# Conditioning products in full precision, in four column strips, spread over three stages

**Profiler page.** The page is one execution under the profiler, slowest core; times in us unless marked ns, Lnnn a source line. Parts: engine busy times, 40 slices in busy tenths (PEclk is TensorE's granted clock), DMA queues, the critical chain, the costliest instruction groups (busy, mean ns, idle before and its releaser), DMA issues.

```text
span 2110.8 us, 31339 instructions
## 1 busy us (share of the span) xinstructions
PE 1950.1 (92%) x10712; PEld 1573.7 (75%) x10712; DVE 1557.6 (74%) x2085; ACT 1188.1 (56%) x1350; POOL 35.8 (2%) x65
## 2 busy tenths in 40 slices
PE   5888899897689999989799999999999999999994
PEld 3555566655569999989478888888888888888883
DVE  6767744596545544457699898989989898998984
ACT  3555522343223333343387777777878777787771
POOL 0000000100200000000000000000000000000000
PEclk9999999799999999999799999999999999999996
DMA  9889823202865555434199999999999999999960
GB/s 296 295 298 316 290 93 101 93 1 73 265 203 195 204 200 209 159 124 154 36 330 358 348 348 348 344 352 358 363 343 344 347 362 347 355 356 344 352 260 24
DMA packets 259702, 537.62 MB, mean 255 GB/s; under 512 B 14861, under 2 KB 51957, under 8 KB 259351
## 3 DMA queue, kind: packets, MB, share of 16 engines
q1 hardware_dynamic: 253906, 516.14, 69.6%
q0 software_dynamic: 3504, 17.64, 2.5%
q10 hardware_dynamic: 2196, 2.61, 0.4%
HBM read 533.32 MB, written 11.35 MB: 258 GB/s over the span
## 4 chain that ended last, share of the span: by engine, by line
PE 81%; DVE 8%; SPq 3%; issue 2%; ACT 2%; DMA 1%; POOL 0%; DVEq 0%; ACTq 0%; PEldq 0%
PE ps L2310 15%; PE ps L2274 10%; PE ps L2276 9%; PE ps L2275 9%; PE ps L1695 8%; PE ps L2097 5%; PE ps L2099 5%; PE ps L2098 5%; SPq L579 2%; PE ps L2222 2%; PE ps L1837 1%; PE ps L1839 1%; PE ps L1838 1%; PE ps L2258 1%; DMA ring<-in_w_ada 1%
## 5 line engine op out<-in xcount | busy, mean ns | idle before, releaser
L1635 DVE TENSOR_TENSOR wlo<-ring,whi 128x1024 fp32r<-128x1024 f32 x672 | 800.2, 1223 | 77.5 <-ACT whi L936 46.6
L936 ACT ACTIVATE whi<-ring 128x1024 fp32r<-128x1024 f32 x672 | 711.6, 1063 | 217.2 <-PE ps L2276 129.6
L2274 PE MATMUL ps<-whi,XTh 128*128 128x512 f32 x896 | 355.0, 396 | 3.0 <-DVE wlo L1635 3.0
L2276 PE MATMUL ps<-whi,XTl 128*128 128x512 f32 x896 | 350.3, 391 | 0.0
L2275 PE MATMUL ps<-wlo,XTh 128*128 128x512 f32 x896 | 349.9, 391 | 0.0
L1432 DVE TENSOR_TENSOR flo<-ring,fhi 128x2048 fp32r<-128x2048 f32 x42 | 96.3, 2293 | 134.9 <-ACT fhi L703 134.9
L2276 PEld LDWEIGHTS ps<-whi,XTl 128*128 128x128 f32 x896 | 168.6, 188 | 36.5
L2274 PEld LDWEIGHTS ps<-whi,XTh 128*128 128x128 f32 x896 | 168.6, 188 | 35.9 <-issue 3.4
L2275 PEld LDWEIGHTS ps<-wlo,XTh 128*128 128x128 f32 x896 | 168.8, 188 | 32.1
L703 ACT ACTIVATE fhi<-ring 128x2048 fp32r<-128x2048 f32 x42 | 80.5, 1916 | 164.0 <-PE ps L2099 163.3
L986 DVE TENSOR_TENSOR alo<-ring,ahi 128x2048 fp32r<-128x2048 f32 x48 | 109.3, 2279 | 53.4 <-ACT ahi L696 53.3
(11 more groups left out here) (377 smaller groups left out, 3166.9 us busy)
## 6 DMA issues: line engine op xcount, KB each, us to landing
ring<-in_w_moe_gu SPq DMA_DIRECT2D x224, 1024.0 KB, 7.0
ring<-in_w_moe_down SPq DMA_DIRECT2D x112, 1024.0 KB, 7.1
ring<-in_w_ada SPq DMA_DIRECT2D x48, 1024.0 KB, 8.5
ring<-in_w_ff_gu SPq DMA_DIRECT2D x28, 1024.0 KB, 5.2
ring<-in_cache_cmp_kv SPq DMA_DIRECT2D x128, 128.0 KB, 3.2
ring<-in_w_ff_down SPq DMA_DIRECT2D x14, 1024.0 KB, 5.1
ring<-in_cache_sel_kv SPq DMA_DIRECT2D x96, 128.0 KB, 2.4
ring<-in_w_conv_in SPq DMA_DIRECT2D x12, 1024.0 KB, 5.1
```

Of the source, the lines that this page charges most:

```text
L936: a.activation(whi[:, i % SPLIT, c0:c0 + HALF], ring[:, (T_MOE + i) % RING, c0:c0 + HALF], ACT.Copy).then_inc(s_split_hi, 1)
L1635: v.tensor_tensor(wlo[:, i % SPLIT, c0:c0 + HALF], ring[:, (T_MOE + i) % RING, c0:c0 + HALF], whi[:, i % SPLIT, c0:c0 + HALF].bitcast(F32) ...
L2274: pe.matmul(out, XTh[:, kc, :], hi, start=kc == 0, stop=False)
L2276: ins = pe.matmul(out, XTl[:, kc, :], hi, start=False, stop=kc == 7)
```

**Starting point.**

| | us |
|---|---|
| median of 3 runs | 2111.84 (2109.54 to 2116.13) |
| profiled execution, span | 2110.8 |
| TensorE busy | 1950.1 (92%) |
| VectorE busy | 1557.6 (74%) |
| ScalarE busy | 1188.1 (56%) |

**Reference program.**

```python
cs = jax.nn.silu(c)
for i in range(DEPTH):                                       # DEPTH = 2
    mod = (cs @ p['w_ada'][i] + p['b_ada'][i])[:, None, :]   # w_ada[i] is 1024 x 6144
    sh1, sc1, g1, sh2, sc2, g2 = jnp.split(mod, 6, axis=-1)
    h = _rmsnorm(x, p['g_norm_mix'][i]) * (1 + sc1) + sh1
    ...  # mixer: sparse attention (i = 0) or gated convolution (i = 1)
    x = x + g1 * y
    h = _rmsnorm(x, p['g_norm_ffn'][i]) * (1 + sc2) + sh2
    ...  # feed-forward: dense (i = 0) or 2 of 8 experts (i = 1)
    x = x + g2 * f
```

**Change tried.** The products take the weights as they lie in the ring, in full precision: nothing is split, and the slot is free when TensorE has read it. A tile is now 256 rows by 1024 columns, and the four quarters of its columns go to four strips of 32 output partitions, with 9 conditioning vectors padded to 32 stationary columns. Four tiles make one of the 12 segments (`modT[:, lay, k]`). 8 tiles stay with the cache tiles (`FIRST`), 12 follow products of the projection, 28 stand between products of the feed-forward's first 28 tiles. The projection now waits for `s_ck_ready` ahead of its first product.

```diff
-SPLIT_A = 2
+FIRST = ["a", "c", "a", "c", "a", "c", "c"] * 2 + ["a", "c", "a", "c", "c", "c"] + ["c"] * 4
+ADA_IN_N = range(2, 14)
...
+        csP = keep_ctx.enter_context(nc.sbuf_tensor("csP", [128, DC, 32], F32))
+        modrow = keep_ctx.enter_context(nc.sbuf_tensor("modrow", [128, 256], F32))
...
+        def ada_tile():
+
+            i = len(ada_at)
+            ada_at.append(len(stream))
+            w = A["w_ada"][i // 24][256 * (i % 4):256 * (i % 4) + 256, 1024 * (i // 4 % 6):1024 * (i // 4 % 6) + 1024]
+            stream.append([(0, 128, w.rearrange("(k p) n -> p k n", p=128), 2)])
+
+        for what in FIRST:
+            if what == "a":
+                ada_tile()
+            else:
+                c = len(cmp_at)
+                cmp_at.append(len(stream))
+                stream.append(("page", "cmp", c % 8, c // 8))
...
+            if i in ADA_IN_N:
+                ada_tile()
...
+        for i in range(TILES_F):
+            if 2 <= i < 28 and i % 4 in (2, 3):
+                ada_tile()
+                ada_tile()
...
+            if n in ada_at:
+                freed.append((s_ada_done, ada_at.index(n) + 1))
...
+        MOD_BANK = [0, 1, 6, 7, 6]
...
+            def mod_rows(s):
+
+                a.wait_ge(s_ada_done, 4 * (s + 1))
+                if s:
+                    a.wait_ge(s_mod_turned, s)
+                a.activation(modrow[:].rearrange("p (h n) -> p h n", h=2), mod_out(s), ACT.Copy).then_inc(s_modrow, 1)
...
-            def ada_step(k):
-                if k >= 2:
-                    pe.wait_ge(s_modrow, k - 1)
-                for kc in range(8):
-                    i = 2 * k + kc // 4
-                    if kc % 4 == 0:
-                        pe.wait_ge(s_lo_ready, 2 * (i + 1))
-                    c0 = 512 * (kc % 4)
-                    pe.matmul(ps[0:18, k % 2, :], csHL[:, kc, :], ahi[:, i % SPLIT_A, c0:c0 + 512], start=kc == 0, stop=False)
-                    ins = pe.matmul(ps[0:18, k % 2, :], csHL[:, kc, :], alo[:, i % SPLIT_A, c0:c0 + 512], start=False,
-                                    stop=kc == 7)
-                    if kc % 4 == 3:
-                        ins.then_inc(s_tile_done, 2)
-                if k:
-                    turn_mod(k - 1)
+            def turn_mod(s):
+
+                pe.wait_ge(s_modrow, s + 1)
+                if s:
+                    pe.wait_ge(s_mod_ready, s)
+                for h in range(2):
+                    ins = pe.transpose(mod_in(s)[:, h, :], modrow[:, 128 * h:128 * h + 128], ident)
                 ins.then_inc(s_mod_turned, 1)
+
+            def ada_step(i, pieces=1):
+
+                s, n = i // 4, 256 // pieces
+                wait_tile(pe, ada_at[i])
+                if i % 4 == 0 and s == 4:
+                    pe.wait_ge(s_mod_ready, 3)
+                for kk in range(2):
+                    kc = 2 * (i % 4) + kk
+                    for h in range(pieces):
+                        for j in range(4):
+                            c0 = 256 * j + n * h
+                            out = (mod_out(s)[:, h, :] if pieces == 2 else ps[:, MOD_BANK[s], 0:256])[32 * j:32 * j + 32]
+                            ins = mm(out, csP[:, kc, :], slot(ada_at[i], 2)[:, kk, c0:c0 + n], kc, 8)
+                ins.then_inc(s_ada_done, 1)
...
+            pe.wait_ge(s_ck_ready, 1)
...
+                        if i in (7, 11, 15):
+                            turn_mod(2 + (i - 7) // 4)
+                        if i in ADA_IN_N:
+                            ada_step(8 + ADA_IN_N.index(i))
...
+                if i % 4 == 2:
+                    pe.wait_ge(s_modrow, 6 + j)
+                if j and i % 4 == 0:
+                    pe.wait_ge(s_mod_ready, 5 + j)
...
-                ins.then_inc(s_tile_done, 2)
+                    if k == 3:
+                        ins.then_inc(s_tile_done, 2)
+                    if (i % 4, k) == (0, 3):
+                        if j:
+                            pe.wait_ge(s_ffn_taken, j)
+                        ada_step(20 + 4 * j, 2)
+                        ada_step(21 + 4 * j, 2)
+                    if (i % 4, k) == (1, 1):
+                        ada_step(22 + 4 * j, 2)
+                        ada_step(23 + 4 * j, 2)
+                    if (i % 4, k) == (3, 1):
+                        pe.wait_ge(s_ffn_silu, j + 1)
+                        turn_mod(5 + j)
```

More of the change, by code:

```diff
@@ L44 @@
 SPLIT_F = 2
-SPLIT_A = 2
 TURN_BANK = [3, 4, 5, 7]
-TILES_A = 48
+FIRST = ["a", "c", "a", "c", "a", "c", "c"] * 2 + ["a", "c", "a", "c", "c", "c"] + ["c"] * 4
+ADA_IN_N = range(2, 14)
 TILES_F = 42
 TILES_N = 10
-SPLIT_AT_N = TILES_A
-SPLIT_AT_F = SPLIT_AT_N + TILES_N
+SPLIT_AT_F = TILES_N
 SPLIT_AT_C = SPLIT_AT_F + TILES_F
@@ L59 @@
           ("rowtok", 512), ("rowhead", 16), ("before", 289), ("repn", 128), ("vbdmask", 16), ("earlier", 128),
-          ("ones", 128), ("iota", 128), ("valid", 3), ("eps", 1), ("fold", 9)]
+          ("ones", 128), ("iota", 128), ("valid", 3), ("eps", 1)]
 AT = {}
@@ L130, in trunk @@
         ada_sb("work_place", [128, 17472], F32)
[L131 to L135, removed]
+        ada_sb("attn_place", [128, 9776], F32)
         kraw = ada_sb("kraw", [128, 2, 256], F32)
@@ L138, in trunk @@
         ada_ctx.close()
+        keep_ctx = ExitStack()
+        keep_ctx.enter_context(nc.sbuf_tensor("keep_place", [128, 29296], F32))
+        csP = keep_ctx.enter_context(nc.sbuf_tensor("csP", [128, DC, 32], F32))
+        modrow = keep_ctx.enter_context(nc.sbuf_tensor("modrow", [128, 256], F32))
+        keep_ctx.close()
         nsa_ctx = ExitStack()
@@ L306, in trunk @@
         s_cexp = sem("s_cexp")
-        s_cs_split = sem("s_cs_split")
+        s_cs_ready = sem("s_cs_ready")
         s_csilu = sem("s_csilu")
@@ L312, in trunk @@
         s_x_ready = sem("s_x_ready")
-        s_mod_half = sem("s_mod_half")
+        s_ada_done = sem("s_ada_done")
         s_mod_ready = sem("s_mod_ready")
@@ L448, in pair @@
                 stream.append([(0, 128, quarter(w, 512 * h, c0, 4, width), 4)])
[L450 to L458, removed]
+        ada_at, cmp_at, ffn_at = [], [], []
+        def ada_tile():
[10 more added lines that the diff above has]
+                stream.append(("page", "cmp", c % 8, c // 8))
         T_GATES = len(stream)
         stream.append([(0, 128, quarter(A["w_nsa_in"][0], 0, 2560, 8, 48), 8)])
-        T_NSA = len(stream)
-        for ct in range(5):
-            pair(A["w_nsa_in"][0], ct * 512)
+        nsa_at = []
+        for i in range(2 * TILES_N):
+            if i % 2 == 0:
+                nsa_at.append(len(stream))
+                stream.append([(0, 128, quarter(A["w_nsa_in"][0], 512 * (i // 2 % 2), 512 * (i // 4), 4, 512), 4)])
+            if i in ADA_IN_N:
+                ada_tile()
         T_SEL = len(stream)
@@ L476, in trunk @@
         T_FU = len(stream)
[L477 to L483, removed]
+        for i in range(TILES_F):
+            if 2 <= i < 28 and i % 4 in (2, 3):
+                ada_tile()
+                ada_tile()
+            ffn_at.append(len(stream))
+            if i < 28:
+                w, r0, c0 = A["w_ff_gu"][0], 512 * (i % 2), FF * (i // 2 % 2) + 512 * (i // 4)
+            else:
+                w, r0, c0 = A["w_ff_down"][0], 512 * ((i - 28) % 7), 512 * ((i - 28) // 7)
+            stream.append([(0, 128, quarter(w, r0, c0, 4, 512), 4)])
         T_CI = len(stream)
@@ L508, in trunk @@
         for n in range(T_MOE):
-            if n in ada_at or T_NSA <= n < T_SEL or n >= T_FU:
+            if n in ada_at:
+                freed.append((s_ada_done, ada_at.index(n) + 1))
+            elif n in nsa_at or n >= T_FU:
                 n_split += 1
@@ L528, in slot @@
         def slot(n, kc=4):
-            w = {4: 512, 8: 48}[kc]
+            w = {2: 1024, 4: 512, 8: 48}[kc]
             return ring[:, n % RING, 0:kc * w].rearrange("p (k n) -> p k n", k=kc)
@@ L542, in turned, with mod_out, mod_in @@
             return src if len(dst.shape) == 2 else src.rearrange("p (k n) -> p k n", n=dst.shape[2])
+        MOD_BANK = [0, 1, 6, 7, 6]
+        def mod_out(s):
+            if s < 5:
+                return ps[:, MOD_BANK[s], 0:256].rearrange("p (h n) -> p h n", h=2)
+            return ps[:, 4:6, 288:416]
+        def mod_in(s):
+            if s < 5:
+                return ps[:, MOD_BANK[s], 256:512].rearrange("p (h n) -> p h n", h=2)
+            return ps[:, 0:2, 288:416]
         J_SEL = 64
@@ L688, in _ @@
             a.activation(rowsCe, rowsC, ACT.Exp, scale=-1.0).then_inc(s_cexp, 1)
[L690 to L696, removed]
+            def mod_rows(s):
[3 more added lines that the diff above has]
+                a.activation(modrow[:].rearrange("p (h n) -> p h n", h=2), mod_out(s), ACT.Copy).then_inc(s_modrow, 1)
             def ffn_hi(i):
-                wait_tile(a, T_FU + i)
+                wait_tile(a, ffn_at[i])
                 if i >= SPLIT_F:
                     a.wait_ge(s_tile_done, 2 * (SPLIT_AT_F + i - SPLIT_F + 1))
```

(145 more changed lines are left out.)

**Outcome.** New time over old: 0.9847, so faster.

The kernel after takes 2082.26 us (median of 4 runs, 2077.54 to 2086.75); the kernel before, on the same chip, 2110.69 us. The ratio is 0.9847, 95% interval 0.9818 to 0.9876: faster by 1.5%, less than half of what was forecast, and outside the range.

The account below looks back on a forecast made before the run. Until 270.5 us split conditioning tiles, their products and cache tiles were taken to alternate as the limit, then TensorE in projection and feed-forward; -125 + 18 + 35 = -72 us gave 2040 us, range 2018 to 2068.

Parts of the forecast that it names:

- at 300 GB/s the transfers of the first stage just keep up with TensorE: First stage, four quarters and gates ending near 145 us: transfers at 300 GB/s were claimed to just keep up.
- the term of 125 us: Stage ahead of the projection: with 8 of 48 conditioning tiles left and no splits, about 125 us removed.
- The forecast for TensorE alone: First stage: products start at 36 us, four quarters of 26 us and the gates' 4.6 us end near 145 us.
- Strips of different columns overlap: Conditioning products on TensorE: four strips overlap, so a tile takes about 0.95 us, against eight starts of 0.23 us and two splits.
- The strongest way to a slower kernel: Strips run one after another, 3.5 us a tile, adding 20, 31 and 71 us in three stages; near 2160 us; slower 0.05.
- What the 12 tiles cost in the projection: Projection: 12 tiles, 11 us plus mode changes, turns and the new wait for rotated keys, give back about 18 us.
- What the 28 tiles cost in the feed-forward: Feed-forward: 28 tiles, 27 us plus 14 entries and seven turns, give back about 35 us.

**Why the prediction's direction was right and its size wrong.**

- **Main cause.** The kernel got faster because 40 of the 64 tiles of 1 MB (48 of weights, 16 of cache) left the stage ahead of the projection: its end moved from 270.5 to 189.8 us, 80.7 us, and 48.8 us were given back where the tiles went (2.6 + 15.1 + 31.1); with small differences elsewhere the span fell by 33.9 us. The product's new form alone, with all 48 tiles left in that stage, took 1.0046 (1.0031 to 1.006) of the time before, and the stage itself 239.5 us from its first product where it took 237.7: without the move, dropping the splits gained nothing, at least as long as the queue has its register loads. That the new form made the move cheap is argued and not shown: a tile takes TensorE 1.00 us, eight starts of split products 0.23 us apart are 1.84, and no run moved tiles in the split form.
- **The step that failed** is the sentence that at 300 GB/s the transfers of the first stage just keep up with TensorE, and with it the term of 125 us that this stage was to lose; it lost 80.7, and 76.0 counted from the first conditioning product. The step priced cache pages by their bytes. A cache tile costs the issuing queue eight register loads of page numbers, 4.6 us, and eight issues, 4.0 us, against 0.43 us for a weight tile of the same size. Sixteen of them are some 138 us of the queue's time (16 x 8.6), where the forecast gave the stage 109 us from its first product. TensorE waited 29.6 us for pages while the transfer engines were 0.42 to 0.67 busy, and at the lower clock after these waits its rows took about 15 us longer. With the 128 loads left out the stage ended at 151.6 us and the kernel took 2040.6 us; with 40 of them left out it took 2058.3.
- **The forecast for TensorE alone** was nearly right: four quarters of about 26 us to an end near 145 us. With the loads left out the compressions start 27.1, 26.1 and 30.7 us apart (the gates are in the last), and the end at 151.6 is 6.6 us late. That this kernel's 2040.6 us meet the forecast of 2040 is in part luck: that loss and 2.8 us that attention and the later stages gained, with 3.8 us less given back, cancel.
- **Why the profile before hid it.** In the kernel before, the same loads ran while the ring was full: the queue waited 61 us for slots in that stage, and leaving the loads out there changed nothing, 0.9997 (0.9977 to 1.0017). The prediction looked at the transfers' share and not at what the queue does when it never has to wait.
- **Strips of different columns overlap:** right. A conditioning tile was predicted at 0.95 us and took 1.00: 16 instructions of 256 columns start 63 ns apart, where the compression's 64 unstripped ones of 256 columns take 220 ns each (14.08 us), 3.5 times as long. The Trainium skill, page "TensorE: Matmul & The Clock Gate", section "Measured speedup vs the span model", lists 2.38 times for three column strips; the trace agrees in kind, with 3.5 for four. The strongest way to a slower kernel that was named, strips that run one after another at 3.5 us a tile, did not happen.
- **What the 12 tiles cost in the projection, forecast 18 us:** right, 17.7: 102.3 against 87.2 us for the projection and 2.6 us more ahead of it, mostly the new wait for the rotated keys (2.3).
- **What the 28 tiles cost in the feed-forward, forecast 35 us:** right within 4, 31.1 us. A pair of tiles there takes 1.9 us to the next product, as these rows of TensorE's timeline show; 14 pairs are 26.6 us, and the seven transposes and the changes between full and strip products share the other 4.5.

```profile
575.14 1.95 PE L1709 MATMUL ps<-ring,csP 128*32 128x128 f32 x64
577.02 0.40 PE L2118 MATMUL ps<-hTh,fhi 128*128 128x288 f32 x1
```

- **The range**, 2018 to 2068 us, left out any limit of the issuing queue and so missed 2082.3.

**What to carry to other kernels.**

Price a transfer twice: by its bytes, and by the instructions that its queue runs for it, register loads and address arithmetic included; a queue that waits for slots today hides the second price, and a change that drains the ring calls it in. When an engine waits for a transfer while the transfer engines are half idle, read the queue's own timeline before anything else; here the eight register loads ahead of each of five tiles were worth about 24 us (2082.3 to 2058.3). The Trainium skill, page "DMA: Bandwidth & Descriptors", section "Rules for kernel authors", says that spreading transfers over several issuing engines brings no bandwidth and only saves issue time; in this stage issue time was what was short, but no run here spread them.

**What the runs showed of the hardware that was not expected.**

- A page number's way from SBUF into a register of the queue takes a load of 266 ns and an operation of 147 ns (medians), and eight of them with what stands between took 4.6 us of the queue. An issue that shows 333 ns comes every 0.5 us, 4.0 us for eight.
- After waits of 3 to 6 us for pages TensorE's next rows ran near half speed: 16 transposes took 3.68 us against 1.97, the lower of its levels of 1.2 and 2.4 GHz, and the granted clock of 50 us stretches fell to 0.83 and 0.76. With the waits gone it was 1.00 and 0.93 from 50 to 150 us. So 26.6 us of waits cost about 15 us more.
- One small transfer can hold the engine that issues it for long. The issue of the router's bias on ScalarE's queue took 2.4 to 17.1 us in the seven kernels, and the first conditioning product started 19.4 to 21.3 us behind its end in each, at 30.3 to 47.3 us. Why it varies is open.
